# Latent attention of a two-block decoder step: scores, probabilities and values of a pair of heads moved into the next pair, and queries and keys turned by VectorE blocks and transfers instead of TensorE

## The chip, the cores and the metric

The kernel runs on one core of a Trainium2 chip. One launch computes two decoder blocks in float32 for 256 tokens of width 2048. The metric is device microseconds of one execution. The kernel before takes 2490.58 us, the median of three runs (2490.3 to 2491.35). The profiled execution took 2490.9 us; its span from the first to the last instruction is 2489.1 us, and the 1.8 us between the two lie around the span.

## The reference, cut to what matters

The change lies in the latent attention (MLA) of the second block. `c_q` and `c_kv` are 512 wide; queries have 16 heads of 128 + 64 columns, keys and values 16 heads of 128 + 128, and the 64 rotated key columns are shared by all heads.

```python
def mla_attention(c_q, c_kv, k_rope_raw, cos, sin, q_norm_g, w_uq, kv_norm_g, w_ukv, ...):
    q = (rms_norm(c_q, q_norm_g) @ w_uq).reshape(b, s, MLA_HEADS, QK_NOPE + QK_ROPE)
    q_nope = rms_norm(q[..., :QK_NOPE], qn_nope_g)
    q_rope = apply_rope(rms_norm(q[..., QK_NOPE:], qn_rope_g), cos[:, :, None], sin[:, :, None])
    kv = (rms_norm(c_kv, kv_norm_g) @ w_ukv).reshape(b, s, MLA_HEADS, QK_NOPE + V_HEAD)
    k_nope = rms_norm(kv[..., :QK_NOPE], kn_nope_g)
    v = kv[..., QK_NOPE:]
    k_rope = apply_rope(rms_norm(k_rope_raw, kn_rope_g), cos, sin)
    def attend(args):          # per block of 128 queries
        sc = q_nope @ k_nope^T + q_rope @ k_rope^T
        p = softmax(where(k_chunk <= q_chunk, sc * scale, -inf))
        return p @ v
o_mla = (mla_y * silu(mla_z)) @ w_mla_out
```

## The kernel before

Nearly all time goes to matrix products with weights from HBM. Each weight matrix is cut into chunks of 512 columns (`uq`: 384), and a chunk into *granules* of two blocks of 128 rows. For full float32 precision every weight is split in two: ScalarE writes the high part (`w_hi`, L1186), VectorE the rest (`w_lo`, L1631), and TensorE makes three products of each (L604 to L606). A granule is 12 matmuls. There are four slots (`SPL = 4`) for split granules, so a split waits until the granule four places earlier has been used (`w_used`), and TensorE waits at the start of each granule until its low part is there (`lo_done`). On every engine the order of the work is written out by hand; each engine runs its own list in order and waits on semaphores.

The 16 heads of MLA are worked on in eight *pairs*, called p = 0 to 7 here. A pair has the chunks `uq` (2 granules) and `ukv` (2 granules), and then chunks that have nothing to do with the heads but keep TensorE at work: `mz` (8 granules) in even pairs, `gc` and `conv_out` (8 and 4 granules) in odd ones. TensorE's four small steps of a pair are placed between these granules by the table `MLA_BACK`: `back(k)` runs the next k of them.

1. A block of ten 128x128 transposes (L687 from `stage`) turns the queries, keys and rotated queries of two heads into PSUM; ScalarE copies them out (L1551).
2. The scores: 16 matmuls (L1021, L1025). VectorE scales, masks and takes the maxima (L2728 to L2731), ScalarE makes the exponentials (L1583).
3. Six 128x128 transposes turn the probabilities (L687 from `work`); ScalarE copies them out (L1551).
4. The values: 12 matmuls (L1044). VectorE multiplies them with the gate and the sums (the *product*, L2749).

VectorE's part of a pair is: reduce the squares of the queries (L2697, L2698), rotate, reduce those of the keys (L2712), eleven small steps of a reciprocal root, three multiplications that write the scaled operands to `stage` (L2720), then the steps named above. In between it splits. `W.back(k)` on ScalarE and VectorE splits as many of the granules as there are slots for (`n = min(SPL - self.lead, self.most)`) and then counts k of them as used (`self.lead += n - k`); so `lead` says how many split granules TensorE still has when it comes to its next small step. In the code before, VectorE runs the splits for the granules behind a small step ahead of its own wait for that step, and the product stands behind the four splits of the next pair:

```python
                W.ahead(4)
                W.back_end()
                dve.wait_ge(unit_done, W.U.at(1))
```

After the last pair four chunks `gm` follow (8 granules each), then `mla_out` and `w_o`. POOL's queue moves squares between partitions elsewhere in the program (16 transfers at a time), not in MLA.

Of the kernel before, what the change touches and what calls it, by code (L numbers as in the profile page):

```python
# [29 lines left out]
ALU = mybir.AluOpType  # L30
# [218 lines left out]
MLA_BACK = ((3, 2, 2, 1), (4, 3, 3, 2))  # L249
# [4 lines left out]
def build(nc, ap, out, scratch):  # L254
# [3 lines left out]
    with ExitStack() as ctx:  # L258
# [118 lines left out]
        kx_mla = area(14, 2)  # L377
        rot = work[:, 12 * DN:12 * DN + 256].rearrange("p (k h n) -> p k h n", k=4, h=2)
        q_squares = work[:, 0:768].rearrange("p (t n) -> p t n", t=T)
        k_squares = work[:, 768:768 + 4 * DN].rearrange("p (t h n) -> p t h n", t=T, h=2)  # L380
        rotated = area(6, 1).rearrange("p (t h n) -> p t h n", t=T, h=2)
        mask3 = area(52.5, 1.5).rearrange("p (k n) -> p k n", k=3)
        qs = area(0, 3).rearrange("p (t n) -> p t n", t=T)
        qnT = area(3, 2).rearrange("p (h s) -> p h s", h=2)
        qrT = area(5, 1)
        knT = area(7, 2).rearrange("p (h s) -> p h s", h=2)
        kvv = area(9, 2).rearrange("p (t n) -> p t n", t=T)
        rop = area(11, 1.5).rearrange("p (b n) -> p b n", b=3)
        krT = area(13, 1)
# [49 lines left out]
        conv_turned, conv_moved = sem("conv_turned"), sem("conv_moved")  # L439
        silz_turned, silz_moved = sem("silz_turned"), [sem(f"silz_moved{k}") for k in range(2)]  # L440
# [82 lines left out]
        def _(pool):  # L523
# [63 lines left out]
        def _(pe):  # L587
# [411 lines left out]
            def mla_pair(ks, uq, ukv, *others, turn=False):  # L999
                chunk(uq)  # L1000
                chunk(ukv)
                if turn:
                    late.append("conv_out")
                background(*others)
                back(ks[0])

                def fill(bk, s):
                    for h in range(2):
                        for t in range(T):
                            last = tr(bk[:, (2 * h + t) * P:(2 * h + t + 1) * P], s[:, t * 256 + h * P:t * 256 + (h + 1) * P])  # L1010
                    return last
                unit(fill)

                unit(fill)
                unit(lambda b, s: turn_four(b, s, 2))
                back(ks[1])
                pe.wait_ge(unit_src, U.at(2))
                pe.wait_ge(unit_free, U.at())
# [11 lines left out]
                back(ks[2])  # L1030
                for h in range(2):
                    def fill(bk, s, h=h):
                        for k in range(3):
                            last = tr(bk[:, k * P:(k + 1) * P], work[:, h * 384 + k * P:h * 384 + (k + 1) * P])
                        return last
                    unit(fill)
                back(ks[3])

                def fill(bk, s):
                    for h in range(2):  # L1040
                        for t in range(T):
                            o = bk[:, t * 256 + h * DV:t * 256 + (h + 1) * DV]
                            for k in range(t + 1):
                                last = mm(o, work[:, 1024 + h * 384 + (t + k) * P:1024 + h * 384 + (t + k + 1) * P],  # L1044
                                          kvv[:, k, h * DV:(h + 1) * DV], start=(k == 0), stop=(k == t))
                    return last
                unit(fill, taken=True)
            for k in range(4):
                o = 7 * (k % 2)
                mla_pair(MLA_BACK[0], *chunks[o:o + 3])  # L1050
                mla_pair(MLA_BACK[1], *chunks[o + 3:o + 7], turn=(k == 0))

            for _ in range(4):
# [114 lines left out]
        def _(act):  # L1168
# [385 lines left out]
            def mla_pair(i, pr):  # L1554
                uq, ukv = mla_cc[(0, 3, 7, 10)[pr]:][:2]
                W.background(1 + pr % 2, False, 2)
                act.wait_ge(w_used, W.E.next(uq.grans))
                a = acc[W.C.slot(2)]
                act.activation(q_squares, a[:, :, 0:384], ACT.Square)
                act.activation(qs, a[:, :, 0:384], ACT.Copy).then_inc(release(uq), 1)  # L1560
                if (i, pr) == (0, 1):
                    conv_split(1, (1,))
                if pr % 2:
                    places.append(side2)
                ks = MLA_BACK[pr % 2]
                W.back(ks[0])
                act.wait_ge(w_used, W.E.next(ukv.grans))
                kv4 = acc[W.C.slot(2)][:].rearrange("p t (h n) -> p t h n", h=2)
                act.activation(k_squares, kv4[:, :, :, 0:DN], ACT.Square)
                act.activation(kx_mla.rearrange("p (t h n) -> p t h n", t=T, h=2), kv4[:, :, :, 0:DN], ACT.Copy)  # L1570
                act.activation(kvv.rearrange("p t (h n) -> p t h n", h=2), kv4[:, :, :, DN:256], ACT.Copy,
                               scale=0.5).then_inc(release(ukv), 1)
                W.back(ks[1])
                for dst, n, g in ((qnT, 512, "mla_qn_nope_g_2"), (knT, 512, "mla_kn_nope_g_2")):
                    evac_unit(dst.rearrange("p h s -> p (h s)"), n, gcol[:, GCOL[g]:GCOL[g] + 1])
                evac_unit(qrT, S)
                W.back(ks[2])
                skip_units(2)
                for h in range(2):
                    act.wait_ge(scored, SC.next())  # L1580
                    for t in range(T):
                        k, o = 2 * h + t, h * 384 + t * P
                        ins = act.activation(work[:, o:o + (t + 1) * P], work[:, o:o + (t + 1) * P], ACT.Exp,  # L1583
                                             bias=sm[:, 16 + k:17 + k], accum_out=sm[:, 24 + k:25 + k])
                    ins.then_inc(unit_src, 1 + h)
                W.back(ks[3])
                for h in range(2):
                    evac_unit(work[:, 1024 + h * 384:1024 + (h + 1) * 384], 384)
                W.ahead(4)
                W.back_end()  # L1590
                skip_units(1)
            for i in range(2):
                for pr in range(4):
                    mla_pair(i, pr)
                    if (i, pr) == (0, 0):
                        conv_split(1, (0,))
# [19 lines left out]
        def _(dve):  # L1616
# [1073 lines left out]
            def mla_pair(i, pr, uq, ukv, *others):  # L2690
                ks = MLA_BACK[pr % 2]
                W.background(len(others), False, 2)
                dve.wait_ge(*released(uq))
                q4 = qs.rearrange("p t (h n) -> p t h n", h=2)
                sq4 = q_squares.rearrange("p t (h n) -> p t h n", h=2)
                four = "p (t h) -> p t h"
                dve.tensor_reduce(sm[:, 4:8].rearrange(four, t=T), sq4[:, :, :, DN:DN + DR], AX.X, ALU.add)  # L2697
                dve.tensor_reduce(sm[:, 0:4].rearrange(four, t=T), sq4[:, :, :, 0:DN], AX.X, ALU.add)  # L2698
                rq = rop[:, 1:3, :].rearrange("p t (h n) -> p t h n", h=2)
# [137 lines left out]
```

## Time and profile before

| | |
|---|---|
| median of three runs | 2490.58 us |
| profiled execution, its span | 2490.9 us, 2489.1 us |
| TensorE busy | 2475.2 us (99%) |
| VectorE, ScalarE busy | 1565.5 us (63%), 1135.8 us (46%) |
| POOL busy | 359.4 us (14%) |
| MLA, from the first `uq` to the first `gm` | about 1882 to 2223 us |

Matmuls overlap: each is shown with the time that it takes to pass, 0.39 us for 512 columns, while the next one starts 0.23 us later. The time of a step is therefore read from start to start, not from the durations. "Idle before" in square brackets is the time that the engine stood still, with what ended it.

### The profile page before, as it was taken

The page shows a single profiled execution, that of the slowest core. Times are in us where ns is not written, and L with a number is a line of the kernel's source. Part 1 is how long each engine was busy: PE and PEld are TensorE (multiplying, and loading weights), DVE is VectorE, ACT ScalarE, POOL GpSimd, SP SyncE. Part 2 cuts the span into 40 slices and gives each one's busy share as a digit, 9 for nine tenths or more (in the row PEclk, how much of TensorE's full clock was granted, in tenths as well). Part 3 has the DMA queues.
Part 4 walks back from the last instruction along what each step waited for, and adds up shares of the span by engine and source line. Part 5 has one row for each costly group of instructions (what it writes and reads, how often), then busy time and mean ns, then how long its engine had stood idle before and what let it go on. Part 6 is the DMA issues. An engine that isn't in the chain of part 4 may idle for free.

```text
span 2489.1 us, 29543 instructions
## 1 busy us (share of the span) xinstructions
PE 2475.2 (99%) x11266; PEld 2041.2 (82%) x11266; DVE 1565.5 (63%) x2144; ACT 1135.8 (46%) x1440; POOL 359.4 (14%) x708
## 2 busy tenths in 40 slices
PE   9999999999999999999999999999999999999999
PEld 7777788888888888888888788888888888888887
DVE  6766665576656555557656765567667757665664
ACT  5344534444444444444545444434445555545443
POOL 1210020033224221122002001002121000013110
PEclk9999999999999999999999999999999999999999
DMA  9755456576666666666556555556665555456664
GB/s 279 228 180 156 163 178 195 187 243 213 209 211 209 217 209 205 197 214 212 192 192 221 192 175 182 172 185 204 209 207 176 172 168 173 152 194 213 204 212 134
DMA packets 257598, 487.45 MB, mean 196 GB/s; under 512 B 30570, under 2 KB 37904, under 8 KB 257072
## 3 DMA queue, kind: packets, MB, share of 16 engines
q1 hardware_dynamic: 233712, 458.37, 57.6%
q0 software_dynamic: 22528, 23.11, 3.2%
q10 hardware_dynamic: 1216, 4.07, 0.5%
q8 instruction: 89, 1.46, 0.2%
q14 instruction: 53, 0.43, 0.0%
HBM read 459.90 MB, written 2.49 MB: 186 GB/s over the span
## 4 chain that ended last, share of the span: by engine, by line
PE 97%; DVE 2%; ACT 1%; issue 0%; DMA 0%; ACTq 0%; DVEq 0%
PE acc L604 28%; PE acc L606 28%; PE acc L605 27%; PE banks L875 2%; PE banks L876 2%; PE banks L874 2%; PE acc L874 1%; PE acc L876 1%; PE acc L875 1%; PE banks L687 1%; PE banks L1044 0%; PE banks L1021 0%; DVE w_lo L1631 0%; ACT w_hi L1186 0%; PE banks L951 0%
## 5 line engine op out<-in xcount | busy, mean ns | idle before, releaser
L1631 DVE TENSOR_TENSOR w_lo<-raw,w_hi 128x1024 fp32r<-128x1024 f32 x864 | 1039.9, 1219 | 763.4 <-ACT w_hi L1186 749.7
L1186 ACT ACTIVATE w_hi<-raw 128x1024 fp32r<-128x1024 f32 x864 | 905.2, 1055 | 1133.7 <-PE acc L606 1030.2
L604 PE MATMUL acc<-w_hi,x_hi_A 128*128 128x512 f32 x1880 | 741.6, 394 | 1.4 <-DVE w_lo L1631 1.4
L606 PE MATMUL acc<-w_hi,x_lo_A 128*128 128x512 f32 x1880 | 732.9, 390 | 0.0
L605 PE MATMUL acc<-w_lo,x_hi_A 128*128 128x512 f32 x1880 | 732.3, 390 | 0.0
L604 PE MATMUL acc<-w_hi,x_hi_B 128*128 128x512 f32 (+1 forms) x1216 | 472.1, 388 | 0.0
L606 PE MATMUL acc<-w_hi,x_lo_B 128*128 128x512 f32 (+1 forms) x1216 | 470.2, 387 | 0.0
L605 PE MATMUL acc<-w_lo,x_hi_B 128*128 128x512 f32 (+1 forms) x1216 | 470.1, 387 | 0.0
L604 PEld LDWEIGHTS acc<-w_hi,x_hi_A 128*128 128x128 f32 x1880 | 353.1, 188 | 83.8 <-issue 11.1
L606 PEld LDWEIGHTS acc<-w_hi,x_lo_A 128*128 128x128 f32 x1880 | 353.0, 188 | 74.3
L605 PEld LDWEIGHTS acc<-w_lo,x_hi_A 128*128 128x128 f32 x1880 | 353.4, 188 | 71.5 <-issue 0.2
L604 PEld LDWEIGHTS acc<-w_hi,x_hi_B 128*128 128x128 f32 x1216 | 228.4, 188 | 47.1 <-DVE w_lo L1631 1.7
L606 PEld LDWEIGHTS acc<-w_hi,x_lo_B 128*128 128x128 f32 x1216 | 228.3, 188 | 45.1
L605 PEld LDWEIGHTS acc<-w_lo,x_hi_B 128*128 128x128 f32 x1216 | 228.5, 188 | 44.3
L535 POOL DMA_DIRECT2D arena<-arena x256 | 135.1, 536 | 654.1 <-DVE arena L1750 569.1
L528 POOL DMA_DIRECT2D arena<-stage x176 | 86.2, 498 | 346.5 <-DVE stage L2201 345.2
L528 POOL DMA_DIRECT2D arena<-arena x112 | 54.8, 498 | 558.0 <-DVE arena L1750 556.9
L535 POOL DMA_DIRECT2D arena<-stage x64 | 33.7, 535 | 261.9 <-DVE stage L1750 245.6
L874 PE MATMUL acc<-w_hi,x_hi_B 128*128 128x512 f32 x176 | 68.6, 390 | 1.2 <-DVE w_lo L1631 1.2
L876 PE MATMUL banks<-w_hi,x_lo_B 128*128 128x512 f32 x176 | 68.5, 389 | 0.0
L874 PE MATMUL banks<-w_hi,x_hi_B 128*128 128x512 f32 x176 | 68.5, 389 | 0.0
L875 PE MATMUL banks<-w_lo,x_hi_B 128*128 128x512 f32 x176 | 68.5, 389 | 0.0
(291 smaller groups left out, 1461.8 us busy)
## 6 DMA issues: line engine op xcount, KB each, us to landing
raw<-in_w_in_dram SPq DMA_DIRECT2D x376, 512.0 KB, 4.4
raw<-in_w_ffn_gate_dram SPq DMA_DIRECT2D x88, 512.0 KB, 4.4
raw<-in_w_ffn_up_dram SPq DMA_DIRECT2D x88, 512.0 KB, 4.5
raw<-in_w_ffn_down_dram SPq DMA_DIRECT2D x88, 512.0 KB, 4.4
raw<-in_w_out_dram SPq DMA_DIRECT2D x32, 512.0 KB, 4.9
raw<-in_w_mem_kv_dram SPq DMA_DIRECT2D x32, 512.0 KB, 4.0
raw<-in_w_mla_out_dram SPq DMA_DIRECT2D x32, 512.0 KB, 4.9
raw<-in_w_o_dram SPq DMA_DIRECT2D x32, 512.0 KB, 3.8
```

The lines of the kernel that those rows point to most:

```text
L528: pool.dma_start(rows[32 * b:32 * b + 32, q, :], squares_[32 * q:32 * q + 32, b].rearrange("p t n -> p (t n)")).then_inc(moved, 16)
L535: pool.dma_start(rows[32 * b:32 * b + 32, :, q, :], squares_[32 * q:32 * q + 32, :, b, :]).then_inc(moved, 16)
L604: mm(o, xh, hi[:, k, :], start=(kt == first_k), stop=False)
L605: mm(o, xh, lo[:, k, :], start=False, stop=False)
L606: last = mm(o, xl, hi[:, k, :], start=False, stop=(kt == (last_k or c.kts) - 1))
L687: return pe.transpose(o, i, ident[0:i.shape[0], 0:i.shape[0]])
L874: mm(o[q][t], xh, hi, start=first, stop=False)
L875: mm(o[q][t], xh, lo, start=False, stop=False)
L876: ins = mm(o[q][t], xl, hi, start=False, stop=last)
L1186: ins = act.activation(w_hi[:, s, 0:n], raw[:, r, 0:n], ACT.Copy)
L1631: ins = dve.tensor_tensor(w_lo[:, s, 0:n], raw[:, r, 0:n], w_hi32[:, s, 0:n], ALU.subtract)
```

## The change

Queries and keys are no longer turned by TensorE. VectorE scales them in place in one area (`heads`, 1280 columns: queries, keys, rotated queries), transposes its 32x32 blocks in one instruction into `stage`, and POOL moves the blocks to their partitions with 16 transfers; ScalarE then takes them (`take_heads`, three copies) at the start of the next pair. Scores, probabilities and values of pair p - 1 run among the granules of pair p: the scores behind `ukv`, the turn of the probabilities after the first `back`, the values after the second. `MLA_BACK` has three numbers now. The last pair's steps run inside the first chunk `gm`. The sums of the exponentials, the areas of memory and the order on VectorE and ScalarE follow from that.

```diff
-MLA_BACK = ((3, 2, 2, 1), (4, 3, 3, 2))
+MLA_BACK = ((3, 2, 3), (4, 4, 4))
...
# POOL
+            for p in range(8):
+                pool.wait_ge(heads_turned, p + 1)
+                for b in range(4):
+                    for q in range(4):
+                        pool.dma_start(heads_rows[32 * b:32 * b + 32, q], heads_squares[32 * q:32 * q + 32, b]).then_inc(heads_moved[p % 2], 16)
...
# TensorE
+            def mla_scores_of(p):
+                pe.wait_ge(heads_taken, p + 1)
+                need(pe, unit_free, U.at(-2))
...
+            def mla_pair(p, uq, ukv, *others):
+                ks = MLA_BACK[p % 2]
+                chunk(uq)
+                chunk(ukv)
+                if p == 1:
+                    late.append("conv_out")
+                background(*others)
+                if p:
+                    mla_scores_of(p - 1)
+                back(ks[0])
+                if p:
+                    mla_turn()
+                back(ks[1])
+                if p:
+                    mla_values(p - 1)
+                back(ks[2])
...
-            for _ in range(4):
+            c = next_one("gm")
+            need(pe, acc_free[C.slot(2)], C.rounds(2))
+            for g in range(c.grans):
+                if g == 0:
+                    mla_scores_of(7)
+                if g == 3:
+                    mla_turn()
+                if g == 6:
+                    mla_values(7)
+                granule(c, g, C.slot(2))
+            C.n += 1
+            for _ in range(3):
                 one("gm")
...
# ScalarE
+            def take_heads(p):
+                act.wait_ge(heads_moved[p % 2], 256 * (p // 2 + 1))
+                for dst, x, g in ((qnT, 0, "mla_qn_nope_g_2"), (knT, 4, "mla_kn_nope_g_2")):
+                    act.activation(dst.rearrange("p h (t q c) -> p (h t) q c", t=T, c=32), heads_turn[:, x:x + 4], ACT.Copy,
+                                   scale=gcol[:, GCOL[g]:GCOL[g] + 1])
+                act.activation(qrT.rearrange("p (t q c) -> p t q c", t=T, c=32), heads_turn[:, 8:10], ACT.Copy).then_inc(heads_taken, 1)
+                act.wait_ge(heads_taken, p + 1)
...
+            def mla_pair(p):
+                uq, ukv = mla_cc[(0, 3, 7, 10)[p % 4]:][:2]
+                ks = MLA_BACK[p % 2]
+                if p:
+                    take_heads(p - 1)
+                W.background(1 + p % 2, False, 2)
+                act.wait_ge(w_used, W.E.next(uq.grans))
...
+                act.activation(q_squares, a[:, :, 0:384], ACT.Square)
+                act.activation(heads_q, a4[:, :, :, 0:DN], ACT.Copy)
+                act.activation(rope_q, a4[:, :, :, DN:DN + DR], ACT.Copy).then_inc(release(uq), 1)
+                if p == 1:
+                    conv_split(1, (1,))
...
+            take_heads(7)
+            mla_exps()
+            W.ahead(2)
+            mla_take_probs()
...
# VectorE
+            def mla_product(p):
+                dve.wait_ge(unit_done, W.U.at(1))
...
             def mla_pair(p, uq, ukv, *others):
                 ks = MLA_BACK[p % 2]
                 W.background(len(others), False, 2)
                 dve.wait_ge(*released(uq))
...
+                rotate(heads_rope, rope_q, 2)
+                if p == 1:
                     conv_split(1, (1,))
                     activations()
...
+                if p:
+                    mla_score()
+                W.back(1)
                 dve.wait_ge(*released(ukv))
                 dve.tensor_reduce(sm[:, 8:12].rearrange(four, t=T), k_squares, AX.X, ALU.add).then_inc(step, 1)
                 dve.wait_ge(step, V.next())
                 rsqrt(12, DN)
+                W.back(1)
+                for x, n, o in ((heads_q, DN, 12), (heads_k, DN, 20), (heads_rope, DR, 16)):
                     r = sm[:, o:o + 4].rearrange(four, t=T).unsqueeze(3).to_broadcast([P, T, 2, n])
+                    ins = TT(x, x, r, ALU.mult)
+                ins.then_inc(step, 1)
+                dve.wait_ge(step, V.next())
+                dve.transpose(heads_squares.rearrange("p b (x c) -> p b x c", c=32),
+                              heads.rearrange("p (x b c) -> p b x c", b=4, c=32)).then_inc(heads_turned, 1)
+                dve.wait_ge(heads_turned, p + 1)
+                W.back(ks[0] - 2)
+                if p:
+                    mla_sums()
                 W.back(ks[1])
+                if p:
+                    mla_product(p - 1)
                 W.back(ks[2])
                 W.ahead(4)
                 W.back_end()
...
+            mla_score()
...
             turn_gated(0)
             W.some(1)
+            mla_sums()
+            W.some(1)
             turn_gated(1)
+            W.some(1)
+            mla_product(7)
```

In the lists below the line numbers behind L are each kernel's own: L1631 and L1676 are the same split of the low part, L2749 and L2761 the product, L604 to L606 and L614 to L616 the granules, L1044 and L1038 the values, L1186 and L1208 the split of the high part.

VectorE before, in the pair p = 3, from its last granule's split to its product:

```order
L1631 TENSOR_TENSOR w_lo<-raw,w_hi 128x1024 [waits hi_done]
L2735 RECIPROCAL sm<-sm 128x4 [waits unit_src]
L2738 TENSOR_TENSOR sm<-sm 128x4 [waits step]
L1631 TENSOR_TENSOR w_lo<-raw,w_hi 128x768 [waits hi_done,step]
L1631 TENSOR_TENSOR w_lo<-raw,w_hi 128x768 [waits hi_done]
L1631 TENSOR_TENSOR w_lo<-raw,w_hi 128x1024 [waits hi_done] x2
L1872 SCALAR_TENSOR_TENSOR arena<-arena,acc 128x1024 [waits acc_free1,w_used]
L1874 TENSOR_TENSOR arena<-arena 128x1024 [waits acc_free0]
L2749 SCALAR_TENSOR_TENSOR arena<-banks,sm,arena 128x128 [waits unit_done,step]
```

There the product is the last step of the pair: four splits of the next pair's granules (two of 768, two of 1024 columns) and the taking of `conv_out` (L1872, L1874) stand ahead of it. VectorE after, in the same pair, from the transpose of the heads to the next pair's first splits:

```order
L2795 STREAM_TRANSPOSE stage<-arena 128x1280 [waits step]
L1676 TENSOR_TENSOR w_lo<-raw,w_hi 128x1024 [waits hi_done,heads_turned]
L2747 RECIPROCAL sm<-sm 128x4 [waits unit_src]
L2750 TENSOR_TENSOR sm<-sm 128x4 [waits step]
L1676 TENSOR_TENSOR w_lo<-raw,w_hi 128x1024 [waits hi_done,step]
L1676 TENSOR_TENSOR w_lo<-raw,w_hi 128x1024 [waits hi_done]
L2761 SCALAR_TENSOR_TENSOR arena<-banks,sm,arena 128x128 [waits unit_done]
L2761 SCALAR_TENSOR_TENSOR arena<-banks,sm,arena 128x128 x3
L1676 TENSOR_TENSOR w_lo<-raw,w_hi 128x1024 [waits hi_done,unit_free]
L1676 TENSOR_TENSOR w_lo<-raw,w_hi 128x1024 [waits hi_done] x3
```

The product moved from behind four splits of the next pair to a place between the splits of the pair's eighth granule (the third L1676) and of its ninth (the fourth).

TensorE after, in the same pair, around the values; eight granules of the pair's twelve lie ahead of them:

```order
L616 MATMUL acc<-w_hi,x_lo_A 128x512
L1038 MATMUL banks<-arena,work 128x128 [waits unit_free,unit_src]
L1038 MATMUL banks<-arena,work 128x128 x5
L614 MATMUL acc<-w_hi,x_hi_B 128x512 [waits lo_done,acc_free0]
L615 MATMUL acc<-w_lo,x_hi_B 128x512
```

The ninth granule (L614 with its wait for `lo_done`) stands directly behind the values; before, the values were the pair's last step.

ScalarE after, where the pair p = 7 goes over into `gm` (`landed3` to `landed6` are the first four granules of `gm`):

```order
L1208 ACTIVATE w_hi<-raw 128x1024 [waits w_used,landed3]
L1208 ACTIVATE w_hi<-raw 128x1024 [waits w_used,landed4]
L1208 ACTIVATE w_hi<-raw 128x1024 [waits w_used,landed5]
L1208 ACTIVATE w_hi<-raw 128x1024 [waits w_used,landed6]
L1579 ACTIVATE arena<-arena,gcol 128x512 [waits heads_moved1]
L1579 ACTIVATE arena<-arena,gcol 128x512
L1581 ACTIVATE arena<-arena 128x256
```

The three copies of `take_heads` (L1579, L1581) are new there; they stand behind the split of the fourth granule of `gm`. TensorE after, at the same place, with the scores of the last pair (L1014, L1018):

```order
L616 MATMUL acc<-w_hi,x_lo_B 128x512
L1014 MATMUL banks<-arena 128x128 [waits unit_free,heads_taken,acc_free1]
L1014 MATMUL banks<-arena 128x256
L1018 MATMUL banks<-arena 128x128 x2
L1018 MATMUL banks<-arena 128x256 x2
```

The scores of the last pair stand directly behind the last granule of `conv_out` on TensorE, and what they wait for stands on ScalarE behind a split that waits for that same granule.

## Rows read from the trace of the kernel before

**Rows 1.** The page: busy time of the engines, clock granted in 40 slices.
```profile
PE 2475.2 (99%) x11266; PEld 2041.2 (82%) x11266; DVE 1565.5 (63%) x2144; ACT 1135.8 (46%) x1440; POOL 359.4 (14%) x708
...
PEclk9999999999999999999999999999999999999999
```

**Rows 2.** Timeline of TensorE, p = 2: start, duration, line, out<-in, shape, count.
```profile
1986.39 1.25 PE L687 MATMUL banks<-cst,stage 128*128 128x128 f32 x10
1987.40 0.47 PE L604 MATMUL acc<-w_hi,x_hi_A 128*128 128x512 f32 x1
...
1990.25 0.39 PE L604 MATMUL acc<-w_hi,x_hi_A 128*128 128x512 f32 x1
...
1992.97 1.47 PE L1021 MATMUL banks<-arena 128*128 128x128 f32 x8
...
1995.23 0.50 PE L604 MATMUL acc<-w_hi,x_hi_A 128*128 128x512 f32 x1
```

**Rows 3.** Timeline of TensorE: the block of ten turns in p = 0 and 1.
```profile
1900.18 1.59 PE L687 MATMUL banks<-cst,stage 128*128 128x128 f32 x10
...
1940.39 1.25 PE L687 MATMUL banks<-cst,stage 128*128 128x128 f32 x10
1942.17 0.51 PE L604 MATMUL acc<-w_hi,x_hi_A 128*128 128x512 f32 x1 [0.53 <-DVE w_lo L1631]
```

**Rows 4.** Timeline of TensorE: the values of p = 1.
```profile
1967.22 1.50 PE L1044 MATMUL banks<-arena,work 128*128 128x128 f32 x12
1968.47 0.42 PE L604 MATMUL acc<-w_hi,x_hi_B 128*128 128x384 f32 x1
```

**Rows 5.** Timeline of VectorE: two splits, a product and the split behind it.
```profile
1940.89 2.36 DVE L1631 TENSOR_TENSOR w_lo<-raw,w_hi 128x1024 fp32r<-128x1024 f32 x2
...
2008.33 1.13 DVE L2749 SCALAR_TENSOR_TENSOR arena<-banks,sm,arena 128x128 f32<-128x128 f32 x4
2009.49 1.22 DVE L1631 TENSOR_TENSOR w_lo<-raw,w_hi 128x1024 fp32r<-128x1024 f32 x1
```

**Rows 6.** Timeline: a granule's end, the split that it frees, copies of ScalarE.
```profile
2028.49 0.38 ACT L1551 ACTIVATE arena<-banks 128x256 f32<-128x256 f32 x1
...
2226.05 0.39 PE L604 MATMUL acc<-w_hi,x_hi_A 128*128 128x512 f32 x1
...
2226.31 1.06 ACT L1186 ACTIVATE w_hi<-raw 128x1024 fp32r<-128x1024 f32 x1 [3.02 <-PE acc L606]
...
2299.59 1.16 ACT L1222 ACTIVATE x_hi_B<-arena 128x512 fp32r<-128x512 f32 x2 [2.97 <-DMA arena<-etmp]
```

**Rows 7.** Timeline, p = 1: first matmul, the gate of `mz`, the third granule's split.
```profile
1919.59 0.42 PE L604 MATMUL acc<-w_hi,x_hi_B 128*128 128x384 f32 x1
...
1919.80 1.27 ACT L1241 ACTIVATE etmp<-acc,sm 128x512 f32<-128x512 f32 x2
...
1933.53 2.36 DVE L1631 TENSOR_TENSOR w_lo<-raw,w_hi 128x1024 fp32r<-128x1024 f32 x2 [0.19 <-ACT w_hi L1186]
```

**Rows 8.** Timeline of VectorE: splits to the end of scaling, scores, two block transposes.
```profile
2015.42 2.40 DVE L1631 TENSOR_TENSOR w_lo<-raw,w_hi 128x1024 fp32r<-128x1024 f32 x2
...
2023.01 2.36 DVE L1631 TENSOR_TENSOR w_lo<-raw,w_hi 128x1024 fp32r<-128x1024 f32 x2
...
2037.92 0.55 DVE L2728 SCALAR_TENSOR_TENSOR work<-banks,arena 128x384 f32<-128x384 f32 x1
...
2039.82 0.41 DVE L2731 TENSOR_REDUCE sm<-work 128x1 f32<-128x256 f32 x1
...
2228.14 1.31 DVE L1750 STREAM_TRANSPOSE arena<-arena 128x512 f32<-128x512 f32 x2
```

**Rows 9.** Timeline of POOL: sixteen transfers of a later turn.
```profile
2229.73 7.84 POOL L528 DMA_DIRECT2D arena<-arena  x16 [329.66 <-DVE arena L1750]
```

**Rows 10.** The DMA issues: KB each, median us from issue to landing.
```profile
arena<-stage POOLq DMA_DIRECT2D x240, 32.0 KB, 3.5
```

**Rows 11.** Timeline of TensorE at the kernel's start.
```profile
5.62 2.18 PE L687 MATMUL banks<-cst,xres 128*128 128x128 f32 x8
```

More of the change, by code:

```diff
@@ L439, in build @@
         conv_turned, conv_moved = sem("conv_turned"), sem("conv_moved")
+        heads_turned, heads_taken, heads_moved = sem("heads_turned"), sem("heads_taken"), [sem(f"heads_moved{k}") for k in range(2)]
         silz_turned, silz_moved = sem("silz_turned"), [sem(f"silz_moved{k}") for k in range(2)]
@@ L1033, in fill, with mla_values @@
                         for k in range(3):
[L1034 removed]
+                            last = tr(bk[:, k * P:(k + 1) * P], mla_scores[:, h * 384 + k * P:h * 384 + (k + 1) * P])
                         return last
                     unit(fill)
[L1037 removed]
+            def mla_values(p):
                 def fill(bk, s):
@@ L1552, in evac_unit, with mla_exps @@
                 W.U.n += 1
[L1554 to L1577, printed above, removed]
+            def take_heads(p):
[5 more added lines that the diff above has]
+                act.wait_ge(heads_taken, p + 1)
+            def mla_exps():
                 skip_units(2)
@@ L1589, in mla_pair @@
                 W.ahead(4)
                 W.back_end()
[L1591 to L1596, printed above, removed]
+                if p:
+                    skip_units(1)
+            for p in range(8):
+                mla_pair(p)
+                if p == 0:
+                    conv_split(1, (0,))
+            take_heads(7)
+            mla_exps()
@@ L2688, in released, with mla_score @@
                 return acc_free[W.C.slot(2, -1)], W.C.rounds(2, 1)
[L2690 to L2699, printed above, removed]
-                TT(rq, q4[:, :, :, DN:DN + DR], rope_g[:, 0, :].unsqueeze(1).unsqueeze(1).to_broadcast([P, T, 2, DR]), ALU.mult).then_inc(step, 1)
-                dve.wait_ge(step, V.next())
-                TS(sm[:, 4:8], sm[:, 4:8], float(DN) / DR, None, ALU.mult)
-                rotate(rotated, rq, 2)
-                if (i, pr) == (0, 1):
-                    conv_split(1, (1,))
-                    activations()
-                j = i * 2 + pr // 2
-                gate, total = cols(silz, j), cols(merged2, j)
-                places.extend([gate] if pr % 2 == 0 else [(side2, total)])
-                W.back(ks[0])
-                dve.wait_ge(*released(ukv))
-                dve.tensor_reduce(sm[:, 8:12].rearrange(four, t=T), k_squares, AX.X, ALU.add).then_inc(step, 1)
-                dve.wait_ge(step, V.next())
-                rsqrt(12, DN)
-                kx = kx_mla.rearrange("p (t h n) -> p t h n", t=T, h=2)
-                for u, (x, n, o) in enumerate(((q4[:, :, :, 0:DN], DN, 12), (kx, DN, 20), (rotated, DR, 16))):
-                    s = stage[:, W.U.slot(4, u), 0:4 * n].rearrange("p (t h n) -> p t h n", t=T, h=2)
-                    r = sm[:, o:o + 4].rearrange(four, t=T).unsqueeze(3).to_broadcast([P, T, 2, n])
-                    last = u == 2
-                    TT(s, x, r, ALU.mult).then_inc(unit_src, 3 if last else 1)
-                    dve.wait_ge(unit_src, SRC.next(3 if last else 1))
-                W.back(ks[1])
-                W.U.next(3)
-                W.back(ks[2])
+            def mla_score():
                 for h in range(2):
@@ L2758, in turn_gated @@
+            for p in range(8):
+                mla_pair(p, *mla_cc[(0, 3, 7, 10)[p % 4]:(3, 7, 10, 14)[p % 4]])
+                if p == 0:
+                    conv_split(1, (0,))
+            mla_score()
             def turn_gated(j):
```

128 lines of the change are left out of this document (75 added, 53 removed).

## The prediction

> **What bounds the kernel now.** The page comes first: TensorE is busy 2475.2 of 2489.1 us and the clock column shows the upper level, 2.4 GHz, in all 40 slices [rows 1]. So a change pays only by taking time out of TensorE's own stream, and it costs whatever it makes TensorE wait. The second view is TensorE's timeline in MLA, read from start to start. From the granule at 1990.25 to the scores at 1992.97 a granule takes 2.72 us; the scores with their restart take 1995.23 - 1992.97 = 2.26 us [rows 2], the values 1968.47 - 1967.22 = 1.25 us [rows 4]. The third view is VectorE's timeline at the same places, since TensorE's granules wait for its splits: there the reader is to see how long a split stands behind something else.
>
> **What goes.** The block of ten turns starts at 1986.39, and the second granule behind it at 1990.25: 3.86 us where one granule takes 2.72, so the block costs 1.14 us [rows 2]. Six of the eight blocks are like that one. In p = 0 the same ten last 1.59 instead of 1.25 us, 0.34 more; in p = 1 the next granule starts 1.78 us after the block began (1942.17 - 1940.39) instead of 1.01, 0.77 more, because it waits for a split [rows 2, 3]. Sum: 8 x 1.14 + 0.34 + 0.77 = 10.2 us saved. Scores, turned probabilities and values stay, 7 + 1 times instead of 8: no term. ScalarE's three copies from PSUM become three from SBUF, VectorE's three multiplications stay: no term.
>
> **What is added in the odd pairs.** The lists decide this. In p = 1, 3, 5 and 7 TensorE runs 4 + 4 granules and then the values. VectorE has split exactly these eight when it comes to the product, and the product waits for the values. The ninth granule's split is queued behind it, and TensorE's next instruction waits for that split. All four slots but those in use are free and ScalarE's high part is long there; only VectorE's queue holds it up. Price: the last value matmul ends 0.25 us after the next could have started (1967.22 + 1.50 against 1968.47) [rows 4]; a signal from TensorE to another engine takes 0.1 (a granule's successor starts at 2226.05, its own last matmul ends some 0.16 later by the 0.39 and 0.23 of the pace, ScalarE starts at 2226.31) [rows 6]; product to split 2009.49 - 2008.33 = 1.16, the split 1.22, and from its end to TensorE 0.06 (1940.89 + 1.22 to 1942.17) [rows 3, 5]. Together 2.79 us, four times: 11.2 us. From below this could be 4 x 1.63 = 6.5, if the split ran beside the product (without the 1.16); from above 4 x 3.2, if each signal took 0.2 more. I take 11.2, the sum of measured steps. In the even pairs the same place is covered: two granules lie split ahead, 5.4 us against 2.8.
>
> **What is added at the end.** The scores of the last pair stand right behind the last granule of `conv_out`. They wait for `take_heads`, which ScalarE issues behind the split of the fourth `gm` granule, and this split waits for that same last granule to free its slot. From the moment at which TensorE could go on: 0.26 until the split starts, 1.06 split, 1.16 for two copies of 512 columns, 0.38 for one of 256 (that one from PSUM), 0.1 signal, less 0.2 since ScalarE's instructions overlap by about 0.1 each [rows 6]: 2.75 us, once. Below it could only be 1.5 if the copies ran beside the split, which one engine's list excludes; above 3.5. In `gm` the eighth split also stands behind a product, but one granule (2.72 and its restart) covers it, just.
>
> **What is added in p = 1.** ScalarE and VectorE have two halves of a convolution to split there as before. TensorE reaches the third granule 4.1 (`uq`, an estimate: two granules at 2.72 x 384/512) + 5.44 (`ukv`) + 2.26 (scores) + 5.5 (two granules and a restart) = 17.3 us after its first `uq` matmul. Before, VectorE could split that granule 1933.53 - 1919.59 = 13.94 us after the same point [rows 7]. Now the product is not in front of it (- 1.16), the gate of `mz` comes later, since no values lie between `mz` and `uq` any more (0.26 + 1.06 + 0.11 = 1.43 after the start instead of 1919.80 - 1919.59 = 0.21: + 1.22) [rows 6, 7], `take_heads` is in front of it on ScalarE (+ 1.44), and the scaling of the scores with its maxima is in front of it on VectorE (2039.82 + 0.41 - 2037.92, less 0.1 overlap, = 2.2) [rows 8]. So the split starts at 17.65 and ends at 18.87: TensorE waits 1.6 us. A second wait follows at the sixth granule: two splits, the keys' reduction and root and the three multiplications took 2023.01 - 2015.42 = 7.59 us, 0.2 of it waiting; with the fourth split inside (1.15), the block transpose (1.31 for 1024 columns, so an estimated 1.64 for 1280) and its own split (1.22) it is there at 17.65 + 11.4 = 29.0 [rows 8], while TensorE, after its first wait, is there at 18.9 + 3 x 2.72 + 0.8 for the turn of six (0.6 of 1.01, and its restart) = 27.9, so it waits 1.1 more. Together 2.7 us; between 0 (my chain is 1.6 us too long) and 5 (it is 1.2 too short at both places). I take 2.7, the sum of the rows.
>
> **What is hidden.** In the other odd pairs VectorE waits for the scores, not for ScalarE, and the same chain reaches the sixth granule 0.1 + 2.2 + 11.4 = 13.7 us after TensorE's first granule; TensorE is there after 0.1 + 5 x 2.72 + 0.7 = 14.4. Cover 0.7 us; a block transpose of 1280 columns twice as long as estimated would cost 1 us in each of three pairs. The transfers: `heads_turned` comes 12.4 us after that first granule, sixteen issues take 7.84 [rows 9], and landing 3.5 more [rows 10]; that is about 24 us, and in the shortest (even) pair ScalarE asks at 23.9 + 2.6 = 26.5. Cover 2.5 us. If that were gone, each us beyond it would delay ScalarE's evacuation of `uq`, which has about 1.4 us more. POOL has no other work in MLA. `ukv` in odd pairs waits for the gate of `mz` to leave its accumulator, 1.43 + 1.27 [rows 7] + some 1.2 for VectorE's instruction of 1024 columns and two signals, 4.1 us after the first `uq` matmul, just as `uq` ends: I take nothing, 0.1 each is possible.
>
> **Sum.** 2490.9 (profiled) - 10.2 + 11.2 + 2.75 + 2.7 = 2497.3 us. The profiled run stands 0.3 above the median, so 2497 in the terms of the median.
>
> **Rivals.**
> A, the forecast: the waits eat the saving and more, 2494.5 to 2500.
> B, the new waits are half as long: VectorE's split runs beside the product (6.5 instead of 11.2) and p = 1 doesn't wait. 2490.9 - 10.2 + 6.5 + 2.75 = 2490. For it: margins of VectorE's chain are my estimates. Against it: in all rows the split behind a product starts only after it [rows 5].
> C, faster: the odd pairs' ninth granule is not held up at all, because the values end before VectorE asks and the product is over in time. 2490.9 - 10.2 + 2.75 + up to 2.7 = 2483.5 to 2486. It decides as soon as the wait behind the values is under 0.6 us per odd pair (4 x 0.6 + 2.75 is 5 below the saving). For it: the kernel before has VectorE late only once in MLA, 0.53 us [rows 3]. Against it: the list puts the split behind the product without condition.
> D, the transfers are late: sixteen take longer beside 512 KB weight transfers. With 5 us more than reckoned, less 3.9 of cover, seven pairs wait 1.1 us each: 2497 + 7.7 = 2505.
> E, the clock falls. TensorE's longest wait so far is at the start, and behind it eight turns took 2.18 us [rows 11] where ten take 1.25 [rows 2], 1.2 lost; the clock column shows the upper level even there [rows 1]. If each of the five waits of about 2.8 us lost 1 to 3 us in this way, the time would be 2502 to 2512. The Trainium skill (TensorE: Matmul & The Clock Gate, "What's actually happening") says that the clock falls to half after TensorE has idled, and rises again with sustained work; by that rule the step is possible here. No run here shows it within MLA, where TensorE has waited 0.53 us at most [rows 3].
>
> **How the numbers follow.** A 0.66, B 0.16, C 0.08, D 0.05, E 0.05. This measurement can tell 0.2%, 5.0 us, from no change; A lies 6.4 above, so a little of it (0.05) falls within, and C's upper end too. Slower: 0.61 of A, D and E: 0.71. Same: B, 0.05 of A: 0.21. Faster: C: 0.08. The range: A's own 2494.5 to 2500 holds too little; down to 2488.5 it takes in most of B, and up to 2503 a part of D and E; what is left out, C and the rest of these, is under 2 in 10.
>
> **What would show it.** In the profile after: no turns from `stage` in MLA; TensorE's wait list shows the split (the L1676 of the change) four times with some 2.6 us each right behind the values of odd pairs, the product between; one wait of some 2.7 us for ScalarE's copies ahead of the last scores; one or two waits of about 1.3 in p = 1. Granules of 2.72 and scores of 2.26 unchanged, clock column unchanged, POOL's block transfers landed before ScalarE asks. The prediction is wrong if TensorE's idle time in MLA is under 10 us (then B or C), or if ScalarE idles at `take_heads` for a transfer in most pairs (D).

## The result, and the profile after

The changed kernel takes 2499.98 us (median of 5 runs, 2499.41 to 2504.7) against 2490.58; ratio 1.004, 95% interval 1.0029 to 1.005. It is slower, by 9.4 us; 2497.0 was forecast, within 2488.5 to 2503. The profiled run took 2499.72 us, 8.8 more than that of before.

The page of the profile after; compare [rows 1]:

```profile
PE 2469.4 (99%) x11186; PEld 2033.7 (81%) x11186; DVE 1575.2 (63%) x2152; ACT 1136.3 (45%) x1448; POOL 422.0 (17%) x836
...
PEclk9999999999999999999999999999999999999999
```

TensorE has 80 instructions and 5.8 us of busy time less, and the program is longer: what was lost is idle time of TensorE, 28.5 us of the span against 13.9. The clock column is as before, but its slices are 62 us long, so it cannot show a fall of a few microseconds; windows of 2 us can.

TensorE's timeline in an even pair (p = 2) and in an odd one (p = 3), from the values to the next granule; columns are start, duration, line, operands, shape, count, and in brackets the idle time before with what ended it:

```profile
1993.03 1.50 PE L1038 MATMUL banks<-arena,work 128*128 128x128 f32 x12
1994.28 0.48 PE L614 MATMUL acc<-w_hi,x_hi_A 128*128 128x512 f32 x1
...
2037.07 1.50 PE L1038 MATMUL banks<-arena,work 128*128 128x128 f32 x12
2041.13 0.47 PE L614 MATMUL acc<-w_hi,x_hi_B 128*128 128x512 f32 x1 [2.57 <-DVE w_lo L1676]
```

In the even pair the step is 1.25 us, as before [rows 4]; in the odd pair 4.06. The same stands at 1955.69, 2126.58 and 2212.06, with 4.07 each: 2.82 us lost, four times. VectorE at the same place (p = 3) shows why:

```profile
2028.01 2.36 DVE L1676 TENSOR_TENSOR w_lo<-raw,w_hi 128x1024 fp32r<-128x1024 f32 x2
2038.60 1.12 DVE L2761 SCALAR_TENSOR_TENSOR arena<-banks,sm,arena 128x128 f32<-128x128 f32 x4 [8.23 <-PE banks L1038]
2039.76 3.50 DVE L1676 TENSOR_TENSOR w_lo<-raw,w_hi 128x1024 fp32r<-128x1024 f32 x3
```

It idles for 8.23 us waiting for the values, does the product, and only then the split that TensorE is waiting for.

What was saved shows in the even pairs, which have no new wait: p = 2 takes 2002.54 - 1966.66 = 35.88 us from its first `uq` matmul to that of p = 3, and 2005.49 - 1968.47 = 37.02 in the kernel before [rows 4]. After, and before:

```profile
1966.66 0.33 PE L614 MATMUL acc<-w_hi,x_hi_B 128*128 128x384 f32 x1
...
2002.54 0.33 PE L614 MATMUL acc<-w_hi,x_hi_B 128*128 128x384 f32 x1
```

```profile
2005.49 0.42 PE L604 MATMUL acc<-w_hi,x_hi_B 128*128 128x384 f32 x1
```

The end, TensorE and then ScalarE: the last granule of `conv_out`, the last scores, the first granule of `gm`:

```profile
2222.80 0.39 PE L616 MATMUL acc<-w_hi,x_lo_B 128*128 128x512 f32 x1
2225.98 1.69 PE L1014 MATMUL banks<-arena 128*128 128x128 f32 x8 [2.79 <-issue]
2227.59 1.65 PE L1018 MATMUL banks<-arena 64*128 64x128 f32 x8
2229.17 0.79 PE L614 MATMUL acc<-w_hi,x_hi_A 128*128 128x512 f32 x1
```

```profile
2223.29 1.06 ACT L1208 ACTIVATE w_hi<-raw 128x1024 fp32r<-128x1024 f32 x1 [1.66 <-PE acc L616]
2224.25 1.32 ACT L1579 ACTIVATE arena<-arena,gcol 128x512 f32<-128x512 f32 x2
2225.47 0.40 ACT L1581 ACTIVATE arena<-arena 128x256 f32<-128x256 f32 x1
```

The scores start 3.18 us after the last matmul of the granule instead of 0.23, so 2.95 us are lost, and ScalarE's steps (one split, three copies) fill them. The scores themselves then take 2229.17 - 2225.98 = 3.19 us where they take 2.26 in [rows 2]. Windows of 2 us over that stretch say why (columns: window, length, busy time of TensorE, its weight loads, VectorE, ScalarE and GpSimd, then the granted clock, the DMA share and GB/s):

```profile
2224.00:2226.00 2.00, 0.02 (x1) 0.06 (x1) 1.62 (x2) 1.88 (x4) 0.00 (x0) 1.00 0.78 246
2226.00:2228.00 2.00, 2.00 (x12) 1.48 (x14) 1.96 (x2) 0.00 (x0) 0.00 (x0) 0.81 0.59 179
2228.00:2230.00 2.00, 2.00 (x10) 1.25 (x9) 0.61 (x2) 0.00 (x0) 0.00 (x0) 0.50 0.25 94
```

Behind the wait the clock falls to half, 1.2 GHz, for some microseconds. Behind the odd pairs' waits of 2.57 us it does not fall in this execution: every window of 2 us there has 1.00.

In pair 1 TensorE waits twice more ahead of its ninth granule:

```profile
1933.71 0.50 PE L614 MATMUL acc<-w_hi,x_hi_A 128*128 128x512 f32 x1 [1.43 <-DVE w_lo L1676]
...
1943.32 0.50 PE L614 MATMUL acc<-w_hi,x_hi_A 128*128 128x512 f32 x1 [0.47 <-DVE w_lo L1676]
...
1955.69 0.47 PE L614 MATMUL acc<-w_hi,x_hi_B 128*128 128x512 f32 x1 [2.57 <-DVE w_lo L1676]
```

From the second half of its scores (1925.67) to the ninth granule it takes 30.02 us; pair 3 takes 27.52 (2013.61 to 2041.13), so 2.50 are lost.

### The profile page after: what moved, and what is told of

It is laid out like the page before. It is cut to its first block, busy times and chain, and to the rows that moved or that the text cites. A ratio compares the mean times of both kernels' runs of the same rounds, so it can differ in the third digit from the quotient of the medians.

```text
span 2497.9 us, 29504 instructions
## 1 busy us (share of the span) xinstructions
PE 2469.4 (99%) x11186; PEld 2033.7 (81%) x11186; DVE 1575.2 (63%) x2152; ACT 1136.3 (45%) x1448; POOL 422.0 (17%) x836
## 3 DMA queue, kind: packets, MB, share of 16 engines
q10 hardware_dynamic: 1216, 4.07, 0.5%
## 4 chain that ended last, share of the span: by engine, by line
PE 95%; DVE 3%; ACT 1%; issue 1%; DMA 0%; SPq 0%; DVEq 0%; ACTq 0%
PE acc L614 28%; PE acc L616 27%; PE acc L615 27%; PE banks L886 2%; PE banks L885 2%; PE banks L884 2%; PE acc L884 1%; PE acc L886 1%; PE acc L885 1%; PE banks L697 1%; DVE w_lo L1676 1%; PE banks L1038 0%; PE banks L1014 0%; ACT w_hi L1208 0%; PE banks L961 0%
## 5 line engine op out<-in xcount | busy, mean ns | idle before, releaser
L1676 DVE TENSOR_TENSOR w_lo<-raw,w_hi 128x1024 fp32r<-128x1024 f32 x864 | 1040.3, 1219 | 725.2 <-ACT w_hi L1208 710.8
L1208 ACT ACTIVATE w_hi<-raw 128x1024 fp32r<-128x1024 f32 x864 | 906.5, 1055 | 1167.3 <-PE acc L616 1058.5
L614 PE MATMUL acc<-w_hi,x_hi_A 128*128 128x512 f32 x1880 | 741.7, 395 | 2.8 <-DVE w_lo L1676 2.8
L616 PE MATMUL acc<-w_hi,x_lo_A 128*128 128x512 f32 x1880 | 732.6, 390 | 0.0
L614 PE MATMUL acc<-w_hi,x_hi_B 128*128 128x512 f32 (+1 forms) x1216 | 471.1, 387 | 10.3 <-DVE w_lo L1676 10.3
L616 PE MATMUL acc<-w_hi,x_lo_B 128*128 128x512 f32 (+1 forms) x1216 | 469.9, 386 | 0.0
L614 PEld LDWEIGHTS acc<-w_hi,x_hi_A 128*128 128x128 f32 x1880 | 353.4, 188 | 86.2 <-issue 11.4
L616 PEld LDWEIGHTS acc<-w_hi,x_lo_A 128*128 128x128 f32 x1880 | 353.1, 188 | 74.5
L614 PEld LDWEIGHTS acc<-w_hi,x_hi_B 128*128 128x128 f32 x1216 | 228.3, 188 | 58.4 <-issue 12.4
L616 PEld LDWEIGHTS acc<-w_hi,x_lo_B 128*128 128x128 f32 x1216 | 228.3, 188 | 45.3
L533 POOL DMA_DIRECT2D arena<-stage x176 | 86.2, 498 | 344.5 <-DVE stage L2246 343.3
L587 POOL DMA_DIRECT2D arena<-stage x128 | 62.6, 497 | 242.4 <-DVE stage L2795 240.7
L540 POOL DMA_DIRECT2D arena<-stage x64 | 33.7, 536 | 261.6 <-DVE stage L1795 244.4
L885 PE MATMUL acc<-w_lo,x_hi_B 128*128 128x512 f32 x176 | 68.5, 389 | 0.0
L886 PE MATMUL acc<-w_hi,x_lo_B 128*128 128x512 f32 x176 | 68.5, 389 | 0.0
```

Source lines behind the costliest of these rows:

```text
L533: pool.dma_start(rows[32 * b:32 * b + 32, q, :], squares_[32 * q:32 * q + 32, b].rearrange("p t n -> p (t n)")).then_inc(moved, 16)
L540: pool.dma_start(rows[32 * b:32 * b + 32, :, q, :], squares_[32 * q:32 * q + 32, :, b, :]).then_inc(moved, 16)
L587: pool.dma_start(heads_rows[32 * b:32 * b + 32, q], heads_squares[32 * q:32 * q + 32, b]).then_inc(heads_moved[p % 2], 16)
L614: mm(o, xh, hi[:, k, :], start=(kt == first_k), stop=False)
L616: last = mm(o, xl, hi[:, k, :], start=False, stop=(kt == (last_k or c.kts) - 1))
L885: mm(o[q][t], xh, lo, start=False, stop=False)
```

## The experiments

Each kernel ran beside the kernel before. What counts is its distance from that kernel in the same set of runs; the changed kernel stands at +9.4 us.

**The ninth granule's split ahead of the product.** On VectorE alone:

```diff
                 W.back(ks[1])
+                if p % 2:
+                    W.ahead(1)
+                    W.lead, W.most = W.lead + 1, W.most - 1
                 if p:
                     mla_product(p - 1)
```

> In the four odd pairs VectorE splits the ninth granule before it waits for the values, instead of behind the product. Theory (the ninth granule waits because its split is queued behind the product): the four waits of 2.57 us go, the step from the values to the next granule falls from 4.07 to about 1.25 us, the time falls by 4 x 2.82 = 11.3 us to about 2488.7 us. First rival (the wait is only pushed on: the tenth granule's split is now the one behind the product and comes late): about half comes back, 2493 to 2496 us, and a wait on VectorE shows at the tenth granule. Second rival (TensorE is held by something else at that place, the ScalarE half of the split or the bank of the values): no change, 2500 us, and the step stays at 4.07 us.

Measured: 2487.45 us (11 runs, 2486.31 to 2488.36), ratio 0.9982 (0.9974 to 0.9991): 4.1 below the kernel before, 13.5 below the changed one in these terms. TensorE and VectorE in p = 3:

```profile
2032.64 1.50 PE L1038 MATMUL banks<-arena,work 128*128 128x128 f32 x12
2033.90 0.48 PE L614 MATMUL acc<-w_hi,x_hi_B 128*128 128x512 f32 x1
```

```profile
2023.59 3.50 DVE L1676 TENSOR_TENSOR w_lo<-raw,w_hi 128x1024 fp32r<-128x1024 f32 x3
2034.18 1.13 DVE L2761 SCALAR_TENSOR_TENSOR arena<-banks,sm,arena 128x128 f32<-128x128 f32 x4 [7.09 <-PE banks L1038]
```

Three splits instead of two lie ahead of the product, the step is 1.26 us, and no wait appears at the tenth granule. The theory holds and both rivals fall. One instruction's place in VectorE's list had turned the change from a gain into a loss. The gain is 2.2 us above the 11.3 expected.

**The last heads ahead of `gm`'s splits.** On ScalarE alone, `take_heads(7)` goes from behind pair 7's `W.ahead(4)` to ahead of it:

```diff
                 W.back(ks[2])
+                if p == 7:
+                    take_heads(7)
                 W.ahead(4)
...
-            take_heads(7)
             mla_exps()
```

> ScalarE takes the last pair's heads before it splits the first granules of the next projection instead of behind the fourth. Theory (the last scores wait for ScalarE's order alone, and the clock falls because of that wait): the 2.95 us go, the granted clock stays at 1.00 between 2222 and 2232 us, the first granules after the scores run at the usual spacing, and some 1.6 us more are saved: 2495.4 us. First rival (the clock falls for the scores themselves, whatever stands before them): only the wait goes, 2497 us, and the clock still shows 0.5 there. Second rival (the last heads' transfers land late): no change, 2500 us, with ScalarE waiting for the transfers.

Measured: 2496.68 us (11 runs, 2494.89 to 2500.72), ratio 1.0021 (1.0012 to 1.003): 5.1 above the kernel before, 4.3 below the changed one. TensorE at the end, and the window that holds the scores:

```profile
2222.61 0.39 PE L616 MATMUL acc<-w_hi,x_lo_B 128*128 128x512 f32 x1
2222.83 1.47 PE L1014 MATMUL banks<-arena 128*128 128x128 f32 x8
2224.24 0.93 PE L1018 MATMUL banks<-arena 64*128 64x128 f32 x8
2225.09 0.50 PE L614 MATMUL acc<-w_hi,x_hi_A 128*128 128x512 f32 x1
```

```profile
2224.00:2226.00 2.00, 2.00 (x14) 1.30 (x13) 1.82 (x2) 0.15 (x1) 0.00 (x0) 1.00 0.75 247
```

At the end both go, the wait and the fall of the clock. From pair 7's ninth granule to the granule behind the values takes 2243.51 - 2211.83 = 31.68 us here and 36.21 in the changed kernel: 4.53, of which 2.95 are the wait and 1.58 the clock. So the scores alone don't bring the clock down here, and ScalarE never waits for the transfers. But in this execution the clock fell in pair 1, behind the wait of 2.57 us, where it had not fallen in the changed kernel's; from the values to the next pair that costs 1.63 us more (1949.80 to 1966.47, against 1951.62 to 1966.66):

```profile
1954.00:1956.00 2.00, 2.00 (x6) 1.63 (x7) 2.00 (x3) 0.00 (x0) 0.00 (x0) 0.60 0.57 91
```

**Pair 1's convolution split, first place.** On both engines `conv_split(1, (1,))` (VectorE's with its `activations()`) goes from behind the queries to behind `W.back(ks[0] - 2)`.

> In pair 1 the convolution's split on VectorE and ScalarE stands behind the split of the sixth granule instead of ahead of the scores' work. Theory (VectorE's queue holds the third and sixth granule's splits of pair 1 behind that work): the waits of 1.43 and 0.47 us go, pair 1 is 2.2 us shorter, 2497.8 us. Rival (the work only moves: the sums, and with them the values and the ninth granule, come late by its 3 us): no gain or up to 2 us of loss, 2500 to 2502 us, with a longer wait at the ninth granule of pair 1.

Measured: 2503.98 us (5 runs: 2497.74, 2497.96, 2503.98, 2504.01, 2505.12), ratio 1.0039 (1.0027 to 1.0052): the median is 12.4 above the kernel before and 3.0 above the changed one. The two waits go, but a new one stands at the seventh granule; TensorE, and ScalarE ahead of it:

```profile
1944.09 0.50 PE L614 MATMUL acc<-w_hi,x_hi_A 128*128 128x512 f32 x1 [1.27 <-DVE w_lo L1676]
```

```profile
1940.37 0.63 ACT L1529 ACTIVATE x_hi_B<-arena 128x512 fp32r<-128x512 f32 x1 [8.16 <-DVE arena L2584]
```

A third thing happened, which neither theory named: ScalarE, which has little to do there, waits 8.16 us for VectorE to reach its half, and the seventh granule's high part is queued behind that. A step that two engines share, put later, holds whichever comes first. The profiled run is 2.0 us shorter than the changed kernel's, but 1.2 of that lie before MLA begins (1881.94 against 1883.17), and pair 1 gains 0.7. The runs lie in two groups some 6 us apart; more on them below.

**The product twice.** In odd pairs VectorE computes the four operations of the product once more, into free space, ahead of them. (The product that runs in an odd pair is that of the pair before, so the number tested in the code is even.)

```diff
                 b = W.bank()
+                if p % 2 == 0:
+                    for k in range(4):
+                        STT(work[:, 768 + k * DV:768 + (k + 1) * DV], b[:, k * DV:(k + 1) * DV], sm[:, 24 + k:25 + k], ...
```

> In the odd pairs VectorE computes the product of the values twice, once into free space: four more operations of 0.28 us before the ninth granule's split. Theory (that split is queued behind the product): each of the four waits grows by 1.12 us to about 3.7 us, in all +4.5 us, 2504.5 us. Addition to it (the clock falls after TensorE waits that exceed those of 2.6 to 2.8 us, as after the 2.95 us of the tail): another 1.6 us at each, 2511 us, with the granted clock below 0.9 behind each of the four. Rival (the product is not on the path): 2500 us.

Measured: 2510.2 us (5 runs, 2508.47 to 2510.84), ratio 1.007 (1.0056 to 1.0084): 18.7 above the kernel before, 9.3 above the changed one. TensorE in p = 3, and the windows behind the wait:

```profile
2041.06 1.50 PE L1038 MATMUL banks<-arena,work 128*128 128x128 f32 x12
2046.16 0.47 PE L614 MATMUL acc<-w_hi,x_hi_B 128*128 128x512 f32 x1 [3.60 <-DVE w_lo L1676]
```

```profile
2046.00:2048.00 2.00, 1.84 (x5) 1.48 (x6) 2.00 (x3) 0.00 (x0) 0.00 (x0) 0.65 0.36 63
2048.00:2050.00 2.00, 2.00 (x6) 1.57 (x5) 1.42 (x2) 0.00 (x0) 0.00 (x0) 0.50 0.97 343
2050.00:2052.00 2.00, 2.00 (x10) 1.65 (x10) 0.30 (x1) 0.84 (x1) 0.00 (x0) 0.99 1.02 351
```

Each wait grew by 1.03 us and the clock fell behind all four. Pair 3 takes 2069.79 - 2017.60 = 52.19 us from scores to scores, 49.56 in the changed kernel: 2.63, of which 1.03 are the wait and 1.6 the clock. By the same reading, from the values to the next pair, the clock cost 1.5 in pair 1 and 1.6 in pair 5; in pair 7, where it stood low for longer, it cost 2.5 (from the values to the last scores 2238.69 - 2217.22 = 21.47 us, against 2225.98 - 2207.99 = 17.99). With the waits that is 11.2. The fall behind the wait of the end did not come in this execution, which gives back 1.6, and MLA began 1.5 later: 11.1, as between the two profiled runs (2510.84 and 2499.72). This is the addition to the theory, not the theory alone.

**All three moves**, with the convolution's split put behind `W.back(ks[1])` on both engines (next experiment):

> The changed kernel with three moves together: the ninth granule's split ahead of the product in odd pairs, the last heads taken ahead of the next projection's splits, and the convolution's split of pair 1 behind the split of the eighth granule on both engines. Theory (the change saves 10.2 us of turns, and all that it gave back stands in these three places): no wait of TensorE on VectorE's low parts or on ScalarE is left from pair 1 to the last scores, the granted clock stays at 1.00, and the time is that of the kernel before less some 10 us: about 2481 us, a ratio of 0.996. Rival (the pairs hold further waits that are hidden behind these): part of it comes back at other granules, 2484 to 2489 us.

Measured: 2481.67 us (5 runs, 2480.77 to 2482.85), ratio 0.996 (0.9948 to 0.9973): 9.5 below the kernel before. It is shorter than both kernels. From pair 1 to the last scores no group of TensorE's instructions has idle time, and the granted clock is 1.00 throughout. Between the profiled runs of this kernel and of the changed one lie 18.05 us; the waits (11.3, 2.95 and 2.5) and the fall of the clock (1.58) add up to 18.3. The change itself, freed of its waits, gives nearly what the sum had for the turns.

**The convolution's split, second place**, alone:

```diff
                 W.back(ks[1])
+                if p == 1:
+                    conv_split(1, (1,))
```

> Pair 1's convolution split stands behind the split of the eighth granule on both engines. Theory (in the trial before, ScalarE waited 8.2 us for VectorE there with the seventh granule's split queued behind it, and that alone kept the gain away): both waits of pair 1 go, no wait of 1.27 us appears, pair 1 takes 49.6 us from scores to scores instead of 52.1, and the time is 2 to 2.5 us below the changed kernel's, 2497.5 us in its common runs. Rival (those splits are late for another reason): pair 1 stays at 51 us or more.

Measured: 2497.11 us (6 runs, 2495.64 to 2503.5), ratio 1.0027 (1.0016 to 1.0039): 5.9 above the kernel before, 3.5 below the changed one. From pair 1's scores to its ninth granule: 1953.42 - 1925.71 = 27.71 us, 2.31 less than 30.02; ScalarE's wait for VectorE there fell to 3.42 us with no split in need behind it. But from scores to scores the pair takes 51.38, not 49.6, since here the clock falls behind the 2.57-us wait of this pair, whereas behind the 2.79-us wait of the end it doesn't:

```profile
1954.00:1956.00 2.00, 2.00 (x7) 1.63 (x6) 2.00 (x3) 0.00 (x0) 0.00 (x0) 0.60 0.78 184
1956.00:1958.00 2.00, 2.00 (x6) 1.52 (x6) 0.68 (x1) 0.00 (x0) 0.00 (x0) 0.54 1.03 381
...
2226.00:2228.00 2.00, 2.00 (x15) 1.27 (x14) 1.47 (x3) 0.00 (x0) 0.00 (x0) 1.00 0.88 254
```

Whether it falls behind the same wait differs from one execution to the next. 51.38 is also the rival's sign (51 us or more), but the splits are no longer late: the clock alone brought it about.

**One more operation** of 128 columns ahead of the product, by the edit of the doubled product with one operation instead of four:

> One more operation of VectorE (0.28 us) ahead of the product in odd pairs, where four more brought the granted clock down behind each of the four waits. Theory one (the clock holds until the waits come near to the 2.95 us of the tail): waits of 2.85 us, the clock at 1.00 behind them in most runs, +1.1 us: 2501 us. Theory two (these waits are already at the edge, where it falls in some of them or in some runs): behind one to four of them 1.5 us more, 2502.5 to 2507.5 us, and the runs spread by several microseconds.

Measured: 2506.2 us (5 runs, 2502.64 to 2507.64), ratio 1.0056 (1.0043 to 1.007): 5.6 above the changed kernel in these terms, for 1.1 us of added work. The four waits are 2.83 us. The windows behind the first, the second, the third and the fourth:

```profile
1956.00:1958.00 2.00, 2.00 (x11) 1.60 (x10) 2.00 (x3) 0.00 (x0) 0.00 (x0) 1.00 0.67 167
...
2044.00:2046.00 2.00, 2.00 (x6) 1.52 (x6) 0.59 (x1) 0.21 (x1) 0.00 (x0) 0.50 0.92 319
...
2128.00:2130.00 2.00, 1.33 (x3) 1.17 (x4) 2.00 (x3) 0.00 (x0) 0.00 (x0) 0.50 0.25 23
2130.00:2132.00 2.00, 2.00 (x6) 1.53 (x5) 1.93 (x2) 0.00 (x0) 0.00 (x0) 0.50 0.88 296
2132.00:2134.00 2.00, 2.00 (x6) 1.52 (x6) 0.00 (x0) 0.00 (x0) 0.00 (x0) 0.50 1.01 368
...
2217.00:2219.00 2.00, 1.74 (x4) 1.48 (x5) 2.00 (x3) 0.00 (x0) 0.00 (x0) 0.50 0.31 48
```

In one execution equal waits have both outcomes: none behind the first, a fall behind the second, third and fourth. The third stands low for longer and costs more: from the values of pair 5 to the next pair it takes 2142.53 - 2124.34 = 18.19 us against 2137.58 - 2122.51 = 15.07, of which 0.26 are the longer wait and 2.86 the clock. Theory two holds. The expectation set these waits beside 2.95 us for the end, which is the time lost there; in the measure of the brackets the end's wait is 2.79, so the two kinds were closer than it took them to be.

## Why the prediction was right, and where it was off

- **Turns gone, 10.2 us: right.** The even pairs p = 2, 4 and 6 are 1.14 us shorter (35.88 for 37.02 between first `uq` matmuls), and the kernel with the waits of all three places removed is 9.5 below the kernel before.
- **Odd pairs, 11.2 us: right in place, cause and size.** 4 x 2.82 = 11.3 in the trace. The trial that moves this split alone takes the waits away; the longer product lengthens them.
- **The end, 2.75 us: right, 2.95.** ScalarE's order is the cause, by the second trial.
- **Pair 1, 2.7 us: right in place, 2.50.** The third granule is late by 1.6, as forecast (1.82 between matmul starts instead of 0.23); the sixth by 0.6, not 1.1, because VectorE's chain from the third granule's split to the end of the sixth's took 10.8 us (1932.44 to 1943.26) where I had 11.4.
- **Hidden work: right.** ScalarE never waited for the heads' transfers in MLA (its waits there are all for TensorE or VectorE), so D falls; they landed in 3.8 us, median, against the 3.5 reckoned. The block transpose of 1280 columns took 1.51 us (1.64 estimated).
- **The clock: the step that was mis-sized.** The sum had it at nothing, and E at 0.05 as an alternative to A. It is neither: the waits of A bring E with them, in part. In the profiled run it fell behind one of the five waits and cost 1.58 us; the end cost 4.53 instead of 2.75. What the Trainium skill (TensorE: Matmul & The Clock Gate, "What's actually happening") says, half clock after idling, this trace now shows, 0.50 in the window 2228:2230. E's own figure, 1 to 3 us at each of the waits, is what the doubled product has. The prediction named an unchanged clock column as a sign of being right; the column is unchanged, with the fall in it.
- **Terms against the profiled run:** -10.2 + 11.3 + 2.5 + 2.95 + 1.58 = 8.1, and 8.8 were measured. The rest is some 0.8 us that the run already had when MLA began (1883.17 against 1882.35); over the eight profiles of kernels with the changed code that start lies between 1881.35 and 1884.66, on both sides of the kernel before, so nothing here shows it to be an effect of the change. The median, 2499.98, lies at the very edge of A's own 2494.5 to 2500, since A's sum has neither the clock nor the later start of MLA.

Partly open: the time of single runs. The kernels that keep the four odd waits scatter by 2.4 to 7.9 us, those without them (first and fifth trial) by 2.1. The timed runs have no trace, but the record has the granted clock of each, averaged over the run, and the longer ones have, with few exceptions, the lower clock. Of the changed kernel's five runs four took 2499.41 to 2500.65 us at 0.999 and one 2504.7 at 0.996; the third trial's two groups are 2497.74 and 2497.96 at 0.999 and 1.000, and 2503.98 to 2505.12 at 0.996 and 0.997; all five of the fifth trial have 1.000. So the scatter goes with the clock; behind which waits it fell in those runs is not on record. The 2.2 us by which the first trial gained more than its waits are not settled by it: its profiled run and the changed kernel's, each with one fall of the clock, behind the wait of the last scores, are 12.8 us apart, 11.3 for the waits and 1.65 from before MLA begins (1881.52 against 1883.17).

## What to carry to other kernels

Pipelining over iterations moves a wait into the list of whichever engine has to finish the old iteration; before such an instruction (here a product that waits 8 us) count how many buffers ahead that engine has already filled, and fill one more. Read the engine's order, not its load: VectorE was 63% busy and idle for 8 us just ahead of the late split. When a planned wait of TensorE is priced, ask for the clock too: add its fall, with a chance, as a part of the same case, not as a rival to it, and look for it in windows of a few microseconds.

## What the runs showed of the hardware

- Behind waits of TensorE of 2.57 to 2.83 us the granted clock fell to 0.5 in some cases and not in others, in one execution and between executions; behind all four of 3.60 us it fell, in pair 7 of that trial already during the wait (0.67 in 2220:2222, and TensorE starts at 2222.33). Most falls cost 1.4 to 1.6 us in the pair lengths; two that stood at half for longer cost 2.5 and 2.9.
- Sixteen transfers of 40 KB from a block transpose, issued by GpSimd at 0.50 us each, landed in 3.8 us at the median beside the weight stream.
